# Winograd weight sums of the MLP: from a scratch buffer, partly on GpSimd, to in place on VectorE

## What was changed

The scratch buffer `QB` goes. After the low half of part 1 of such a tile, VectorE forms the four sums one after another in the weight buffer itself, each of 128x512, in both layers; parts 2 and 3 are read from there. The GpSimd adds of layer 1 go. The weight buffer of such a tile is released after the low half of its last part instead of after that of part 1. In one place ScalarE's splitting stops ahead of part 2 of such a tile when VectorE will not yet have reached the sums.

```diff
             if by == "s":
-                q = QB[SEVEN.index(tiles[m][0][2]) % 2]
-                return (r[:, :, 0:512], r[:, 1:2, 512:1024], q[:, 0:2, :], q[:, 2:4, :])[x]
+                return (r[:, :, 0:512], r[:, 1:2, 512:1024], r[:, :, 512:1024], r[:, :, 0:512])[x]
...
                 if m >= NRAW:
-                    w.wait_ge(*at("lo", last_half[m - NRAW] - (2 if tiles[m - NRAW][6] == "s" else 0)))
-                    if tiles[m - NRAW][6] == "s":
-                        w.wait_ge(*at("q", last_half[m - NRAW]))
+                    w.wait_ge(*at("lo", last_half[m - NRAW]))
...
-                        weights_to(i + 2 + HI_AHEAD)
+                        weights_to(before_sums(i + 2 + HI_AHEAD, last_half[tile_of[i]] + LO_AHEAD))
...
+            def before_sums(n, lows):
+                for i in range(lows, n):
+                    if tiles[tile_of[i]][6] == "s" and part_of(i) == 2:
+                        return i
+                return n
...
-                    m = tile_of[i] + 1
-                    if m < len(tiles) and tiles[m][6] == "s" and i == last_half[m - 1] - 1:
-                        weights_added(m)
                     w.wait_ge(*at("hi", i))
...
                     e.tensor_tensor(l, raw_half(i), h.bitcast(F32), ALU.subtract).then_inc(*up("lo", ("lo", i)))
+                    if tiles[tile_of[i]][6] == "s" and part_of(i) == 1:
+                        weights_added(i)
...
-            def weights_added(m):
...
-                e.tensor_tensor(q[:, 0:2, :], r[:, 0:4:3, :], bc(r[:, 1:2, :], 128, 2, 512), ALU.add).then_inc(*up("qs", ("q", i + 2)))
-                if layer:
-                    return
-                w.wait_ge(*at("q", i + 2))
-                e.tensor_tensor(q[:, 2, :], q[:, 0, :], r[:, 3, :], ALU.add).then_inc(*up("qs", ("q2", i)))
-                w.wait_ge(*at("q2", i))
-                e.tensor_tensor(q[:, 3, :], q[:, 2, :], r[:, 2, :], ALU.add).then_inc(*up("qs", ("q", i + 3)))
+            def weights_added(i):
+                r = v3(raw[tile_of[i] % NRAW], 2)
+                b11, b12, b21, b22 = r[:, 0, 0:512], r[:, 0, 512:1024], r[:, 1, 0:512], r[:, 1, 512:1024]
+                w.wait_ge(*at("lo", i))
+                e.tensor_tensor(b22, b22, b12, ALU.add).then_inc(*up("qs", ("q3", i)))
+                w.wait_ge(*at("q3", i))
+                e.tensor_tensor(b12, b12, b11, ALU.add).then_inc(*up("qs", ("q", i + 1)))
+                w.wait_ge(*at("q", i + 1))
+                e.tensor_tensor(b11, b11, b22, ALU.add).then_inc(*up("qs", ("q2", i)))
+                w.wait_ge(*at("q2", i))
+                e.tensor_tensor(b21, b21, b11, ALU.add).then_inc(*up("qs", ("q", i + 2)))
                 w.wait_ge(*at("q", i + 2))
...
             row_scales("mlp1")
-            def weights_added(k, p):          # GpSimd, layer 1
...
-                e.tensor_tensor(q[:, 2, :], q[:, 0, :], r[:, 3, :], ALU.add).then_inc(*up("po", ("q2", i)))
...
-                e.tensor_tensor(q[:, 3, :], q[:, 2, :], r[:, 2, :], ALU.add).then_inc(*up("po", ("q", i + 3)))
-            for k, p in enumerate(SEVEN):
-                weights_added(k, p)
             row_scales("sec")
```

More of the change, by code:

```diff
@@ L273, in program @@
         VW = av(9216, 2048, 4)
-        QB = [av(9216 + 2048 * i, 2048, 4) for i in range(2)]
         dtab, dtmp = av(DT, 3072, 8), av(4096, 3072, 8)
@@ L2510, in pool_program @@
             row_scales("mlp1")
-            def weights_added(k, p):
-                i = first_half["w2", 1, p]
-                q, r = QB[k % 2], v3(raw[tile_of[i] % NRAW], 4)
-                w.wait_ge(*at("q", i + 2))
-                e.tensor_tensor(q[:, 2, :], q[:, 0, :], r[:, 3, :], ALU.add).then_inc(*up("po", ("q2", i)))
-                w.wait_ge(*at("q2", i))
-                e.tensor_tensor(q[:, 3, :], q[:, 2, :], r[:, 2, :], ALU.add).then_inc(*up("po", ("q", i + 3)))
-            for k, p in enumerate(SEVEN):
-                weights_added(k, p)
             row_scales("sec")
```

## The computation

```python
def _mlp(x, norm_g, w1, w2):          # w1: 1024 x 4096, w2: 4096 x 1024
    h = _rmsnorm(x, norm_g)
    return jnp.square(jax.nn.relu(h @ w1)) @ w2

for layer in range(2):
    x = x + mixer[layer](x)           # attention in layer 0, retention in layer 1
    x = x + _mlp(x, mlp_norm[layer], w_mlp_in[layer], w_mlp_out[layer])
```

## Where the time went without the edit

| | us |
|---|---|
| measured, median of 3 (lowest to highest) | 980.78 (980.69 to 980.98) |
| profiled execution, its own time | 980.78 |
| its span in the trace | 979.2 |
| TensorE matmul busy | 962.9 (98%) |
| VectorE busy | 774.8 (79%) |
| ScalarE busy | 599.0 (61%) |
| GpSimd busy | 202.6 (21%) |

### Its profile

The page is one execution under the profiler, slowest core; times in us unless marked ns, Lnnn a source line. Parts: engine busy times, 40 slices in busy tenths (PEclk is TensorE's granted clock), DMA queues, the critical chain, the costliest instruction groups (busy, mean ns, idle before and its releaser), DMA issues.

```text
span 979.2 us, 15269 instructions
## 1 busy us (share of the span) xinstructions
PE 962.9 (98%) x5810; PEld 845.1 (86%) x5810; DVE 774.8 (79%) x1143; ACT 599.0 (61%) x987; POOL 202.6 (21%) x207
## 2 busy tenths in 40 slices
PE   9999999989998999999999999999999999999997
PEld 8878899988997888888889899998888888988885
DVE  6888678999877676786668888788767989878884
ACT  6688666556675554444547665665545867766662
POOL 2731017990000202220003212210550110000000
PEclk9999999999999999999999999999999999999999
DMA  9985545556555654435555655664544463643631
GB/s 342 297 226 188 173 129 184 183 193 202 185 179 166 198 197 154 140 130 180 196 184 172 215 162 192 206 216 146 182 160 170 134 210 97 204 131 129 215 130 44
DMA packets 110344, 174.81 MB, mean 179 GB/s; under 512 B 4288, under 2 KB 73024, under 8 KB 110272
## 3 DMA queue, kind: packets, MB, share of 16 engines
q1 hardware_dynamic: 109840, 173.40, 53.9%
q10 hardware_dynamic: 432, 0.44, 0.1%
HBM read 172.78 MB, written 1.05 MB: 178 GB/s over the span
## 4 chain that ended last, share of the span: by engine, by line
PE 86%; DVE 8%; issue 2%; POOL 1%; DMA 1%; SPq 1%; ACT 1%; POOLq 0%; DVEq 0%; ACTq 0%
PE ps L469 19%; PE ps L470 18%; PE ps L471 18%; PE ps L529 8%; PE ps L576 7%; PE ps L527 5%; DVE wlo L1640 4%; PE ps L545 2%; PE ps L740 1%; PE ps L720 1%; PE ps L526 1%; PE ps L543 1%; PE ps L708 1%; DMA xs<-in_x 1%; PE ps L664 1%
## 5 line engine op out<-in xcount | busy, mean ns | idle before, releaser
L1640 DVE TENSOR_TENSOR wlo<-raw,whi 128x1024 fp32r<-128x1024 f32 (+1 forms) x312 | 377.0, 1235 | 45.2 <-ACT whi L1107 35.5
L1107 ACT ACTIVATE whi<-raw 128x1024 fp32r<-128x1024 f32 (+1 forms) x312 | 307.1, 1022 | 41.3 <-PE ps L471 19.0
L469 PE MATMUL ps<-hT,whi 128*128 128x256 f32 x584 | 166.0, 284 | 0.4 <-issue 0.3
L471 PE MATMUL ps<-hT,wlo 128*128 128x256 f32 x584 | 165.2, 283 | 0.0
L470 PE MATMUL ps<-hT,whi 128*128 128x256 f32 x584 | 165.2, 283 | 0.0
L469 PE MATMUL ps<-whi,hT 128*128 128x512 f32 (+1 forms) x312 | 122.1, 391 | 0.9 <-DVE hT L1724 0.9
L471 PE MATMUL ps<-whi,hT 128*128 128x512 f32 (+1 forms) x312 | 120.0, 385 | 0.0
L470 PE MATMUL ps<-wlo,hT 128*128 128x512 f32 (+1 forms) x312 | 119.9, 384 | 0.0
L529 PE MATMUL ps<-hT,whi 128*128 128x512 f32 x336 | 119.8, 396 | 0.0
L469 PEld LDWEIGHTS ps<-hT,whi 128*128 128x128 f32 x584 | 111.5, 191 | 3.4 <-issue 2.0
L470 PEld LDWEIGHTS ps<-hT,whi 128*128 128x128 f32 x584 | 111.5, 191 | 1.0
(11 more groups left out here) (255 smaller groups left out, 1721.6 us busy)
## 6 DMA issues: line engine op xcount, KB each, us to landing
raw<-in_w SPq DMA_DIRECT2D x64, 1024.0 KB, 5.5
raw<-in_w_in SPq DMA_DIRECT2D x34, 1024.0 KB, 5.2
raw<-in_w_in_o SPq DMA_DIRECT2D x24, 1024.0 KB, 5.1
raw<-in_w_out_o SPq DMA_DIRECT2D x8, 1024.0 KB, 4.9
raw<-in_w_in_e SPq DMA_DIRECT2D x5, 1024.0 KB, 12.0
raw<-in_w_mem SPq DMA_DIRECT2D x4, 1024.0 KB, 11.6
raw<-in_w_out_e SPq DMA_DIRECT2D x4, 1024.0 KB, 5.0
raw<-in_w_out SPq DMA_DIRECT2D x4, 1024.0 KB, 4.9
```

The costliest lines, as they stand in the source:

```text
L469: e.matmul(o, a[0], b[0], start=start, stop=False)
L471: return e.matmul(o, a[1], b[0], start=False, stop=stop)
L1107: e.activation(split_half(i)[0], raw_half(i), ACT.Copy).then_inc(*up("hi", ("hi", i)))
L1640: e.tensor_tensor(l, raw_half(i), h.bitcast(F32), ALU.subtract).then_inc(*up("lo", ("lo", i)))
```

## Expected

TensorE was taken to bound both MLPs, VectorE counting only where TensorE waits. No gain in layer 1 and -1 to +2 us from layer 0's crowded stretch on 980.8 gave likeliest 981.2 us, range 978.0 to 985.0.

## On the chip

Run time went up by 0.73%.

The changed kernel takes 987.79 us (median of four, 987.41 to 988.41) against 980.74 us: a ratio of 1.0073, 95% interval 1.0055 to 1.0090. It is 7 us slower. The profiled execution took 987.2 us with a span of 985.4 us, 6.2 us more than before.

A forecast was written before the change was run, and what follows sets the result against it.

The forecast's parts named there:

- The step that failed: Layer 1: three tiles in some 55 us add 4.6 us of VectorE work to 8.6 us idle; absorbed, no gain.
- The price of the work: VectorE sums: 0.69 us on 128x512, 1.22 us the double one; per tile 0.16 us more in layer 0, 1.54 in layer 1.
- the 14 us forecast for layer 1 alone: Layer 1: VectorE takes over GpSimd's adds, 1.54 us more per tile, about 14 us over nine tiles.
- The precedent: Layer 0, 222 to 270 us: three VectorE adds with GpSimd idle never starved TensorE, so layer 1 should absorb them.
- The rival: Consecutive tiles: sums right before use delay parts 2 and 3, about 985 us; slower by over 0.2% had chance 0.32.
- Its lower clock: In the way to slower: TensorE waits a fraction of a microsecond at several tiles and runs at a lower clock after.
- The crowded stretch of layer 0: Layer 0, 200 to 222 us: VectorE 20.85 of 22 us busy, TensorE short by 2.6; 1 us less to 2 more.
- The later release of the weight buffer: Weight buffer released later: should cost nothing, with the DMA queues about 60% busy.

The follow-up runs named there:

- two runs that shortened it: The changed kernel writing to the scratch buffer with the early release, 986.14 us; the changed kernel without its last two adds, 981.89 us.

## Looking back

### Why the prediction was wrong

Forecast were 981.2 us, 978.0 to 985.0, with no change as the likeliest case. Measured were 987.79 us, 7 us slower and outside the range.

- **The main cause: the place of the sums.** The four sums of a w2 tile moved from a spot where VectorE stood idle to a spot between two instructions that TensorE is waiting on: the low half (the remainder left by rounding) of the tile's part 1 and that of its part 2, the first made of sums. Between the start of the activations' low half and that of the low half of part 2, VectorE took 1.60 us before and takes 4.62 us after, in the same tile of layer 1. Where two tiles of this form (those with block sums) follow each other, part 2 and the w1 part behind it come late, and TensorE loses 0.8 us per pair, four pairs a layer, and 1.57 to 3.19 us at three pairs of layer 0. With the same four adds in the old place the kernel took 980.62 us, against 980.52 us before the change; with the four adds in the new place, but written to the scratch buffer and with the early release of the weight buffer, 986.14 us.

- **The step that failed:** "Three such tiles fall into some 55 us: 4.6 us more VectorE work where 55 - 46.39 = 8.6 us are idle", so layer 1 would absorb the adds. It lost 2.62 us, and layer 0 lost 4.27 us. The price of the work was right: an add took 0.69 us, as forecast, and VectorE's total grew by 7 us, less than the 14 us forecast for layer 1 alone, as the low halves of the weights took 1,211 ns on average instead of 1,235. But the idle time was counted as an average and taken to be free wherever the adds stand. It lies in one spot, ahead of the low half of a w1 part, where VectorE waits for ScalarE (1.80 us in one panel), and the adds left that spot. After the change VectorE waits there still, 0.99 us in the same panel. The Trainium skill, "PSUM — Partial Sum Buffer", section "Engine vs sequencer instructions", calls the queues of ScalarE, VectorE and GpSimd strict FIFO. This case's trace agrees: in those 0.99 us VectorE could have formed the sums of the activations, whose input ScalarE had finished at 639.44 us, but it starts them at 641.57 us, behind the low half that it waited for.

- **The precedent was read too far.** Layer 0 had run with three VectorE adds, without GpSimd beside it and without starving TensorE, and this was taken as proof that layer 1 could. The work does fit in the old place, as the 980.62 us with four adds there show. That said nothing of the new place: the same stretch of layer 0 (222 to 270 us) lost TensorE time as well, 46.05 us busy of 48 after the change.

- **The rival was right in kind.** The prediction named, as the way to slower, sums formed right before use that delay parts 2 and 3 in consecutive tiles, at fractions of a microsecond each, about 985 us; all that is slower by over 0.2% had a chance of 0.32. That is what happened, in eight pairs of 0.8 us and more, and it was put about 3 us too low. Its lower clock did not come: after the change the granted clock is 1.00 of full speed through both MLPs.

- **The crowded stretch of layer 0** (200 to 222 us) was put at 1 us less to 2 us more, as the weight sums would mostly still come ahead of the activations' low half that TensorE waits for. This step failed too: in the changed kernel's trace they come behind that low half in all 18 tiles. So TensorE's wait for it did shrink, from 4.5 to 2.3 us in all, but the low halves of the weights came late in its place. The pair beside GpSimd's products and sums for the decay table lost 3.19 us, and the next pair, at about 220 to 240 us with GpSimd idle again, 1.67 us; with that GpSimd work left out of both kernels they lost 0.79 and 0.78 us, and the changed kernel was still 6.02 us behind.

- **The later release of the weight buffer shows no cost,** as forecast, as far as the traces tell: in the MLPs ScalarE waits for no load in either trace. No run tried the release alone: early release, scratch buffer and one wait less between the first two adds gave back 1.4 us together by the medians. In layer 1 they gave back 0.1 us a pair, which is the size of the wait alone.

- Left open is why the first pair of layer 0 loses 1.56 us with GpSimd's products or without. A wait of 0.64 us for a small GpSimd result stands in VectorE's row there in both kernels; taking it away was not tried.

### What to carry to other kernels

Idle time of an engine that runs in program order belongs to a place, not to the engine: before moving work, look up in its timeline which idle stretch the work fills now, and which instructions will stand behind it in the new place. A share of 84% busy with TensorE at 100% says nothing about a row of VectorE instructions that TensorE will wait on; add up that row, from the event that releases it to the result that is needed, for the worst sequence of tiles, and compare it with what TensorE does meanwhile. Once TensorE waits on such a row, what is taken out of the row comes back about one to one: in two runs that shortened it, 0.12 us less gave back 0.1 us per tile pair of layer 1, and 0.50 us less gave back 0.50.

### What the runs showed of the hardware

- Two VectorE adds of 0.69 us start 0.60 us apart when nothing stands between them and 0.72 us apart with a wait on the one before. The Trainium skill, "VectorE: DVE Perf Modes", section "The DRAIN you can't avoid", measured eight copies as equally long with a semaphore after each and after the last alone, and says that the semaphore costs nothing extra there. Here the wait cost 0.12 us an operation, and for these adds the measurement decides. The same section also says that a next operation that is not held starts earlier, and with that the trace agrees: without a wait the second add starts 0.08 us before the first one's 0.68 us are over.

- In the kernel before, TensorE stood idle for 2.56 us and then ran slower: the granted clock in the stretch from 214 to 228 us is 0.88 on average. Busy time by stretch of the kernel before (columns as in the profile ahead), and its TensorE timeline:

```profile
214.00:228.00 14.00, 11.44 (x62) 9.63 (x61) 12.78 (x16) 5.87 (x8) 4.11 (x3) 0.88 0.46 150
```

```profile
220.43 0.50 PE L469 MATMUL ps<-whi,ur 128*128 128x512 f32 x1 [2.56 <-DVE ur L2046]
...
220.99 0.39 PE L471 MATMUL ps<-whi,ur 128*128 128x512 f32 x1
221.22 0.49 PE L469 MATMUL ps<-whi,ur 128*128 128x512 f32 x1
221.52 0.63 PE L470 MATMUL ps<-wlo,ur 128*128 128x512 f32 x1
221.94 0.63 PE L471 MATMUL ps<-whi,ur 128*128 128x512 f32 x1
```

  The starts go from 0.23 to 0.42 us apart, at 1.2 instead of 2.4 GHz. After the change, waits of up to 1.8 us in the MLPs were followed by no such stretch.

- Beside GpSimd's scalar products (128x384) the first and third add of a tile took 0.87 and 0.96 us and the second and fourth 0.69 us, in two tiles of the changed kernel. Beside GpSimd's tensor sums (128x384) two adds of the kernel before took 1.39 us each. Both are in the same MLP.
